# Layer 0's modulation vector: rows against columns, and the gate's third in another place

## The chip, the cores and the metric

The kernel runs on one core of a Trainium2 chip, in one launch. The metric is the device time of one execution in microseconds (us). The kernel before takes 2695.65 us (median of 3 runs, 2692.67 to 2707.01). The core has five engines that run side by side: TensorE (PE; its weight loads are listed apart as PEld), VectorE (DVE), ScalarE (ACT), GpSimd (POOL) and SyncE (SP), which here only issues DMAs. They are ordered by semaphores alone.

## What is computed

Two layers of a trunk over 1024 latent tokens and 256 context tokens, 1024 channels wide. What matters here is the head of each layer:

```python
silu_c, silu_cc = silu(c), silu(c_ctx)            # two vectors of 1024
mod_x = silu_c  @ w_ada[l] + b_ada[l]             # w_ada[l]: 1024 x 3072, float32
mod_c = silu_cc @ w_ada[l] + b_ada[l]
shift, scale, gate = split(mod, 3)                # 1024 each, for latent and for context tokens
h = rmsnorm(x, g_pre) * (1 + scale) + shift       # input of every projection of the layer
...                                               # projections, four branches, merge
x_new = x + gate * rmsnorm(y, g_post)             # at the very end of the layer
```

So shift and scale stand in front of everything that a layer does, and the gate is wanted only at its end, where it is read as a row (multiplied by `g_post` first).

## The kernel before

**Passes.** The work is four passes: layer 0 on the context tokens (`p.ctx`, `p.opens`), layer 0 on the latent tokens, and the same for layer 1. Only the first one calls `modulation`; layer 1's vector is made inside layer 0's merge and is not touched.

**Weights.** Projections, merge and output projection read their weights as units of 128 x 512 float32 through a ring of four slots. SP loads a unit into `w_raw` (L479), ACT rounds it to `w_hi` (`split_high`), POOL subtracts to get `w_lo` (L566), and PE multiplies hi x hi, hi x lo and lo x hi in float32r (`three`, L665). A slot can be loaded again when POOL is done with it and converted again when PE is, so at most four units are ahead of PE. SP issues its loads in program order: whatever SP waits for holds back the loads behind it.

**Modulation, before.** SP issues eight strips of `w_ada`, 128 rows of 3072 numbers (1536 KB) each, at most two ahead of what has landed (L504). They lie at the start of SBUF, where the normalized tokens `hT` lie later. On PE (`modulation`) the two silu vectors stand still: for each of the 8 strips the stationary operand is `sT[:, :, k]`, 128 x 2, and 512 columns of `w_ada` at a time move past it, six products per strip, into six banks of `ps` as two rows of 3072. These products are in plain float32. DVE then adds the bias to the six banks (rows of 2 x 512), multiplies the gate's part with `norm_post` (`mod_gate`), PE turns the 16 blocks of shift and scale into columns (L689), and DVE makes `modT` of them. ACT writes the gate row to a scratch tensor `gate_rows` in DRAM and waits until it has landed.

**Normalization.** For each of 8 blocks k of 128 channels: PE turns the tokens (`turn_tokens`, L697), DVE applies scale and shift (`norm_tmp`, L1759), ACT rounds to `hT_hi`, POOL (even k) or DVE (odd k) subtracts to get `hT_lo`. PE turns block k when DVE has done block k - 4.

**First projection.** `project(p, 6, True)` makes the tiles of 128 columns A_Q to A_Q + 3, A_K and A_V: two units and 24 matmuls of 128 x 256 for each tile. ACT moves each tile out, DVE splits the queries. Then come `turn_values`, four more tiles, and the attention.

Of the kernel before, what the change touches and what calls it, by code (L numbers as in the profile page):

```python
# [23 lines left out]
ALU = mybir.AluOpType  # L24
# [3 lines left out]
P = 128  # L28
D = 1024
KT = D // P  # L30
# [126 lines left out]
def trunk(nc, a, out):  # L157

    with ExitStack() as ctx:
        def at(name, shape, offset, dt=F32):  # L160
            words = int(np.prod(shape[1:])) * (1 if dt != BF16 else 0.5)
            assert SBUF_START + 4 * (offset + words) <= 229368, name
            return nc.alloc_sbuf_tensor_at(name, shape, dt, offset=SBUF_START + 4 * offset)
# [3 lines left out]
        Z = 16384  # L167
# [12 lines left out]
        def const(name, shape, dt=F32):  # L180
# [34 lines left out]
        w_ada = at("w_ada", [P, KT, 3 * D], 0)  # L215
        m_rows = at("mod_rows", [P, 3 * D], W)
        m_bias = at("mod_bias", [P, 3 * D], W + 3072)
        m_gpost = at("mod_gpost", [P, D], W + 6144)
        m_gate = at("mod_gate", [P, D], W + 7168)
# [12 lines left out]
        m_mask = at("mask_f32", [P, 2, P], W + 10240)  # L232

        n_sq = at("norm_square", [P, 4, 512], W + 14336)
        n_tmp = at("norm_tmp", [P, 4, 512], Z + 8192)
# [78 lines left out]
            "silu_c", "mod_rows", "mod_saved", "mod_cols", "gate_made", "log_exp", "log_one", "log_ln",  # L314
# [150 lines left out]
        def _(eng):  # L465
# [35 lines left out]
            def ada(layer, k):  # L501
                if k > 1:
                    eng.wait_ge(ada_in[k - 2], 16)
                eng.dma_start(w_ada[:, k, :], a["w_ada"][layer][k * P:(k + 1) * P, :]).then_inc(ada_in[k], 16)  # L504

            def modulation(p):
                for k in range(KT):
                    ada(p.layer, k)

            def fourier(p):  # L510
                if p.ctx:
# [30 lines left out]
            for p in passes:  # L542
                l = p.layer
                if not p.full:
                    tiles(l, A_K, 2)
                    tiles(l, R_K, 4)
                    continue
                tiles(l, A_Q, 2)
                if p.ctx:
                    modulation(p)  # L550
                tiles(l, A_Q + 2, F_U - 2)
                tiles(l, F_Z, 2)
                tiles(l, F_U, 2)
                fourier(p)
                for b in range(p.NB):
                    merge(p, b)
# [100 lines left out]
        def _(eng):  # L657
# [6 lines left out]
            def mm(dst, lhsT, rhs, start, stop):  # L664
                return eng.matmul(dst, lhsT, rhs, start=start, stop=stop)  # L665
# [10 lines left out]
                mm(dst, a_hi, b_lo, False, False)  # L676
                return mm(dst, a_lo, b_hi, False, stop)

            def modulation(l):
                eng.wait_ge(sem["silu_c"], tally.take("silu_c"))  # L680
                for k in range(KT):
                    eng.wait_ge(ada_in[k], 16)
                    for n in range(6):
                        ins = mm(ps[0:2, n, :], sT[:, :, k], w_ada[:, k, n * 512:(n + 1) * 512], k == 0, k == KT - 1)
                        if k == KT - 1:
                            ins.then_inc(sem["mod_rows"], tally.up("mod_rows"))
                eng.wait_ge(sem["mod_saved"], tally.take("mod_saved", 6))
# [374 lines left out]
            for p in passes:  # L1062
# [6 lines left out]
                    turn_values(p, R_V + 1, R_V)  # L1069
                    continue  # L1070
                if p.ctx:
                    modulation(p.layer)
                elif p.kept:
                    eng.wait_ge(sem["y_out"], tally.now("y_out"))
                norm(p)
# [2 lines left out]
                if p.kept:  # L1078
                    project(p, 2, True)
                    late_keys(passes[p.n - 1])  # L1080
                    project(p, 2)
                    late_states(passes[p.n - 1])
                    project(p, 2)
                else:
                    if p.done:
                        for name in ("hT_low", "hT_low_odd"):
                            eng.wait_ge(sem[name], tally.now(name))
                    project(p, 6, True)
                    if p.done:
                        eng.wait_ge(sem["y_out"], tally.now("y_out"))  # L1090
# [31 lines left out]
        def _(eng):  # L1122
# [52 lines left out]

            def modulation(p):
                l = p.layer
                small_tables(l)
                eng.dma_start(m_bias[0:2, :], a["b_ada"][l:l + 1, :].partition_broadcast(2).rearrange("p a n -> p (a n)")).then_inc(sem["small_in"], tally.up("small_in", 16))
                eng.dma_start(m_gpost[0:2, :], a["norm_post"][l:l + 1, :].partition_broadcast(2).rearrange("p a n -> p (a n)")).then_inc(sem["small_in"], tally.up("small_in", 16))  # L1180
# [363 lines left out]
            for p in passes:  # L1544
# [23 lines left out]
                tile_range(p, A_K, A_Z)  # L1568
                if not p.ctx:
                    values_high(p)  # L1570
                tile_range(p, A_Z, B_U)
                stage_end(eng, tally, "act")
                attention(p)
# [27 lines left out]
        def _(eng):  # L1601
# [76 lines left out]
            def modulation(p):  # L1678
                eng.wait_ge(sem["silu_c"], tally.take("silu_c"))
                for s in range(2):  # L1680
                    eng.tensor_copy(s4[:, :, s], sT[:, s, :]).then_inc(sem["dve_own"], tally.up("dve_own"))
                eng.wait_ge(sem["dve_own"], tally.now("dve_own"))
                for s in range(2):
                    tt(s4[:, :, 2 + s], sT[:, s, :], s4[:, :, s].bitcast(F32), ALU.subtract).then_inc(sem["dve_own"], tally.up("dve_own"))
                eng.wait_ge(sem["small_in"], tally.take("small_in", 16 * 6))
                for step in range(4):
                    log_gamma(step)
                scaled(p, 0)
                for n in range(6):
# [7 lines left out]
                for s in range(2):  # L1697
                    eng.tensor_copy(mod[:, s, 1, :], cols[:, 0:KT, s]).then_inc(sem["dve_own"], tally.up("dve_own"))
                    eng.scalar_tensor_tensor(mod[:, s, 0, :], cols[:, KT:2 * KT, s], 1.0, gpre[:, :],
                                                  ALU.add, ALU.mult).then_inc(sem["dve_own"], tally.up("dve_own"))  # L1700
                eng.wait_ge(sem["dve_own"], tally.now("dve_own"))

            def mean(p, b):

# [471 lines left out]
            for p in passes:  # L2176
# [42 lines left out]
                stage_end(eng, tally, "dve")  # L2219


INPUTS = ("x", "ctx", "w_ada", "b_ada", "norm_post", "w_in", "attn_sink", "ret_decay", "w_o_attn", "w_out")
TABLES = ("rope", "dft_x", "dft_c", "dft_head", "mask", "ident", "ret", "small")


# [23 lines left out]
```

## Time and profile before

| | |
|---|---|
| median of 3 runs | 2695.65 us |
| the profiled execution's own time | 2698.42 us |
| its span in the trace | 2696.3 us |
| PE busy | 94% of the span |
| mean granted TensorE clock | 0.978 |
| first matmul of the modulation | 12.45 us |
| end of the modulation's matmuls | 56.08 us |
| first matmul of the projection | 64.81 us |

All times of the trace count from the start of the span. A float32 product appears as two records of TensorE, each with its own weight load. A record's duration is longer than its share of the engine, as records overlap; what one costs is the step from one start to the next, or the length of a stretch over the number of its records. In "128*128 128x64" the first pair is the stationary operand, 128 rows by 128 columns, and 64 is the number of columns that move past it. The granted clock 1.00 is 2.4 GHz and 0.50 is 1.2 GHz.

### The profile page before, as it was taken

To read this page: it belongs to the slowest core of one execution; us is meant where nothing else is said; L and a number is where in the kernel's file an instruction comes from. 1 tells how busy PE (TensorE), PEld (TensorE's weight loads), DVE (VectorE), ACT (ScalarE), POOL (GpSimd) and SP (SyncE) were. 2 spreads that over 40 slices of the span, in tenths; PEclk is the share of its full clock that TensorE was granted. 3 is DMA by queue.
4 is the path that set the end of the run, shared out by engine and by line. 5 is a ranking of instruction groups with operands and counts; after the bars stand their busy time and mean duration, and the time that the engine had idled before them with its cause. 6 is when DMAs were issued, how large, how long until landed. Compare 5 with 4: busy or idle time off the path is not lost.

```text
span 2696.3 us, 39857 instructions
## 1 busy us (share of the span) xinstructions
PE 2544.5 (94%) x13081; PEld 2127.9 (79%) x13081; DVE 1143.2 (42%) x1668; ACT 1127.4 (42%) x2343; POOL 1238.1 (46%) x1008
## 2 busy tenths in 40 slices
PE   7887979999999899999999979999999899999997
PEld 2887977799888767777888867898888788888886
DVE  2443655387244333233244366492535233343332
ACT  2635543287211454434433343594214433343332
POOL 1566963222222268865555442222213455555553
PEclk9888999999999999999999999999999999999999
DMA  6345653100121155544433431001211333344333
GB/s 234 99 120 159 177 184 100 45 1 14 47 66 30 32 149 159 160 133 129 146 112 106 145 114 43 20 1 41 62 36 38 102 110 111 110 135 146 109 110 120
DMA packets 392345, 266.58 MB, mean 99 GB/s; under 512 B 16262, under 2 KB 361494, under 8 KB 390682
## 3 DMA queue, kind: packets, MB, share of 16 engines
q1 hardware_dynamic: 379552, 231.26, 28.9%
q10 hardware_dynamic: 12668, 33.67, 3.5%
q8 instruction: 76, 1.25, 0.2%
q14 instruction: 49, 0.40, 0.0%
HBM read 255.42 MB, written 9.45 MB: 98 GB/s over the span
## 4 chain that ended last, share of the span: by engine, by line
PE 79%; issue 8%; POOL 6%; DVE 4%; ACT 2%; DMA 1%; DVEq 0%; ACTq 0%; POOLq 0%; SPq 0%
PE ps L665 76%; POOL w_lo L566 6%; PE ps L824 2%; DVE softmax_stats L1873 1%; DVE a_probT_lo L1614 0%; DMA w_ada<-in_w_ada 0%; PE ps L764 0%; DVE r_prev L1970 0%; DVE a_out_sum L1614 0%; DVE norm_tmp L1759 0%; ACT a_prob L1302 0%; PE ps L810 0%; DVE proj_raw L1614 0%; DMA w_raw<-in_w_in 0%; PE ps L697 0%
## 5 line engine op out<-in xcount | busy, mean ns | idle before, releaser
L566 POOL TENSOR_TENSOR w_lo<-w_raw,w_hi 128x512 fp32r<-128x512 f32 x834 | 1134.1, 1371 | 1118.9 <-ACT w_hi L1134 1110.3
L665 PE MATMUL ps<-hT_hi,w_hi 128*128 128x512 f32 (+1 forms) x2528 | 949.9, 376 | 46.3 <-POOL w_lo L566 26.7
L1134 ACT ACTIVATE w_hi<-w_raw 128x512 fp32r<-128x512 f32 x834 | 517.7, 629 | 1019.3 <-PE ps L665 855.9
L665 PE MATMUL ps<-hT_hi,w_lo 128*128 128x512 f32 (+1 forms) x2528 | 934.9, 370 | 0.0
L665 PE MATMUL ps<-hT_lo,w_hi 128*128 128x512 f32 (+1 forms) x2528 | 934.8, 370 | 0.0
L665 PEld LDWEIGHTS ps<-hT_hi,w_hi 128*128 128x128 f32 x2528 | 484.4, 192 | 142.9 <-POOL w_lo L566 26.7
L665 PEld LDWEIGHTS ps<-hT_hi,w_lo 128*128 128x128 f32 x2528 | 484.1, 191 | 79.4
L665 PEld LDWEIGHTS ps<-hT_lo,w_hi 128*128 128x128 f32 x2528 | 485.2, 192 | 75.7
L1614 DVE TENSOR_TENSOR merge_tmp<-merge_tmp,ps 128x512 f32<-128x512 f32 (+1 forms) x160 | 101.4, 634 | 671.5 <-PE ps L665 418.7
L1614 DVE TENSOR_TENSOR merge_tmp<-merge_tmp 128x512 f32<-128x512 f32 (+1 forms) x120 | 172.4, 1437 | 4.1
L665 PE MATMUL ps<-yT_hi,w_hi 128*128 128x512 f32 (+1 forms) x400 | 148.3, 371 | 10.8 <-DVE yT_lo L1614 4.2
L1873 DVE TENSOR_REDUCE softmax_stats<-ps 128x1 f32<-128x641 f32 (+2 forms) x144 | 107.0, 744 | 103.8 <-PE ps L665 102.9
L665 PE MATMUL ps<-yT_lo,w_hi 128*128 128x512 f32 (+1 forms) x400 | 147.7, 369 | 0.0
L665 PE MATMUL ps<-yT_hi,w_lo 128*128 128x512 f32 (+1 forms) x400 | 147.6, 369 | 0.0
L665 PE MATMUL ps<-w_hi,total_hi 128*128 128x512 f32 x288 | 115.0, 399 | 6.3 <-POOL w_lo L566 5.5
L1614 DVE TENSOR_TENSOR a_probT_lo<-ps,a_probT_hi 128x512 fp32r<-128x512 f32 (+1 forms) x184 | 111.6, 611 | 6.3 <-ACT a_probT_hi L1314 3.4
L665 PE MATMUL ps<-w_hi,total_lo 128*128 128x512 f32 x288 | 113.6, 395 | 0.0
L665 PE MATMUL ps<-w_lo,total_hi 128*128 128x512 f32 x288 | 113.6, 394 | 0.0
L1302 ACT ACTIVATE a_prob<-ps,softmax_stats 128x641 f32<-128x641 f32 (+2 forms) x144 | 106.7, 741 | 16.2 <-DVE softmax_stats L1873 14.4
L597 POOL COPY a_one_over<-softmax_stats 128x128 f32<-128x128 f32 x64 | 18.8, 294 | 191.8 <-DVE softmax_stats L1883 191.8
L1314 ACT ACTIVATE a_probT_hi<-ps 128x512 fp32r<-128x512 f32 (+1 forms) x184 | 92.6, 542 | 10.5 <-PE ps L824 9.4
L665 PEld LDWEIGHTS ps<-yT_hi,w_hi 128*128 128x128 f32 x400 | 75.8, 190 | 24.6 <-DVE merge_tmp L1614 7.0
(252 smaller groups left out, 2879.1 us busy)
## 6 DMA issues: line engine op xcount, KB each, us to landing
w_raw<-in_w_in SPq DMA_DIRECT2D x512, 256.0 KB, 2.9
w_raw<-in_w_o_rest SPq DMA_DIRECT2D x120, 256.0 KB, 2.7
w_raw<-in_w_out SPq DMA_DIRECT2D x80, 256.0 KB, 2.6
w_ada<-in_w_ada SPq DMA_DIRECT2D x8, 1536.0 KB, 8.9
w_raw<-in_w_ada SPq DMA_DIRECT2D x48, 256.0 KB, 2.8
w_raw<-in_w_o_attn SPq DMA_DIRECT2D x40, 256.0 KB, 2.7
w_raw<-in_dft_x SPq DMA_DIRECT2D x32, 256.0 KB, 2.7
x_tile_first<-in_x ACTq DMA_DIRECT2D x8, 512.0 KB, 6.6
```

What stands on the lines that cost most here:

```text
L566: eng.tensor_tensor(w_lo[:, r, :], raw[:, r, :], w_hi[:, r, :].bitcast(F32), ALU.subtract).then_inc(sem["w_split"], tally.up("w_split"))
L597: eng.tensor_copy(over_cols[p.s][:, g % 2, :].rearrange("p (h d) -> p h d", d=HD), soft[:, heads_of(g), 2:3].to_broadcast([P, 2, HD])).the ...
L665: return eng.matmul(dst, lhsT, rhs, start=start, stop=stop)
L824: last = eng.transpose(dst[:, j, hh, :], prob[:, 2 * (g % 2) + hh, w], ident[:, :])
L1134: return eng.activation(dst, src, func, **kw)
L1302: eng.activation(prob[:, n % 4, 0:L + CTX + 1], s_view, ACT.Exp, bias=soft[:, k, 0:1], scale=1.0, accum_out=soft[:, k, 1:2]).then_inc(sem[ ...
L1314: eng.activation(pT_hi[:, 2 * c:2 * c + blocks, heads_of(g), :], turned_chunk(c, blocks), ACT.Copy).then_inc(sem[f"pT_high{c}"], tally.up( ...
L1614: return eng.tensor_tensor(dst, x, y, op)
L1873: eng.tensor_reduce(soft[:, n % 4, 0:1], view, AX.X, ALU.max, negate=True).then_inc(sem["max"], tally.up("max"))
```

## The change

SP loads `w_ada` in two parts: eight strips of shift and scale (2048 numbers wide, 1024 KB), at most three ahead, and eight strips of the gate (1024 wide, 512 KB) into a place of their own. The gate's strips 0 and 1 come right behind, strips 2 to 7 behind the units of tiles A_Q + 2 and A_Q + 3 in SP's order. On PE the weights stand still and the two silu vectors move: the stationary operand is a 128 x 128 block of `w_ada`, the moving one is 128 x 2, and each product gives 2 columns in bank 6 of `ps`; 16 blocks for each strip of shift and scale, 8 for each of the gate (bank 7). The gate's products stand elsewhere: strip 0 after the turning of block 5, strip 1 after block 7, strips 2 to 7 between the second and the third tile of the first projection. No rows have to be turned for shift and scale; the gate is turned into a row by one transpose after the six tiles, copied by ACT and written to `gate_rows`, and ACT does not wait for it to land. DVE adds biases in columns (128 x 16, 128 x 8). The context tokens are loaded before the small tables instead of after them.

```diff
-            def modulation(p):
+            def shift_and_scale(p):
                 for k in range(KT):
-                    ada(p.layer, k)
+                    if k > 2:
+                        eng.wait_ge(ada_in[k - 3], 16)
+                    eng.dma_start(w_ada[:, k, :], a["w_ada"][p.layer][k * P:(k + 1) * P, 0:2 * D]).then_inc(ada_in[k], 16)
+
+            def gate_columns(p, first, last):
+                for k in range(first, last):
+                    if k > 2:
+                        eng.wait_ge(ada_in[k - 3], 32)
+                    else:
+                        eng.wait_ge(ada_in[k + KT - 3], 16)
+                    eng.dma_start(w_ada_gate[:, k, :], a["w_ada"][p.layer][k * P:(k + 1) * P, 2 * D:3 * D]).then_inc(ada_in[k], 16)
...
                 tiles(l, A_Q, 2)
                 if p.ctx:
-                    modulation(p)
-                tiles(l, A_Q + 2, F_U - 2)
+                    shift_and_scale(p)
+                    gate_columns(p, 0, 2)
+                tiles(l, A_Q + 2, 2)
+                if p.ctx:
+                    gate_columns(p, 2, KT)
+                tiles(l, A_Q + 4, F_U - 4)
...
-            def modulation(l):
+            def modulation():
                 eng.wait_ge(sem["silu_c"], tally.take("silu_c"))
                 for k in range(KT):
                     eng.wait_ge(ada_in[k], 16)
-                    for n in range(6):
-                        ins = mm(ps[0:2, n, :], sT[:, :, k], w_ada[:, k, n * 512:(n + 1) * 512], k == 0, k == KT - 1)
...
-                for c in range(2 * KT):
-                    last = eng.transpose(ps[:, 6, 2 * c:2 * c + 2], m_rows[0:2, c * P:(c + 1) * P], ident[0:2, 0:2])
+                    for c in range(2 * KT):
+                        last = mm(ps[:, 6, 2 * c:2 * c + 2], w_ada[:, k, c * P:(c + 1) * P], sT[:, :, k],
+                                  k == 0 and c == 0, k == KT - 1 and c == 2 * KT - 1)
                 last.then_inc(sem["mod_cols"], tally.up("mod_cols"))
+
+            def gate_columns(first, last):
+                for k in range(first, last):
+                    eng.wait_ge(ada_in[k], 32)
+                    for c in range(KT):
+                        ins = mm(ps[:, 7, 2 * c:2 * c + 2], w_ada_gate[:, k, c * P:(c + 1) * P], sT[:, :, k],
+                                 k == 0 and c == 0, k == KT - 1 and c == KT - 1)
...
+            def gate_row():
+                eng.wait_ge(sem["gate_cols"], tally.take("gate_cols"))
+                eng.transpose(ps[0:2 * KT, 7, 0:P], m_gate[:, :, :], ident[:, :]).then_inc(sem["gate_turned"], tally.up("gate_turned"))
...
                         turn_tokens(p, b, k, k % 4)
+                        if p.opens and k in (5, 7):
+                            gate_columns((k - 5) // 2, (k - 3) // 2)
...
+                elif p.opens:
+                    project(p, 2, True)
+                    gate_columns(2, KT)
+                    project(p, 4)
+                    gate_row()
...
                 for step in range(3):
                     log_gamma(step)
-                tokens(p, 0)
                 squares(p, 0)
-                eng.wait_ge(sem["gate_made"], tally.take("gate_made"))
-                eng.dma_start(gate_rows[l], m_gate[0:2, :]).then_inc(sem["gate_out"], tally.up("gate_out", 16))
-                eng.wait_ge(sem["gate_out"], tally.now("gate_out"))
...
-                for n in range(6):
-                    eng.wait_ge(sem["mod_rows"], tally.take("mod_rows"))
-                    c = slice(n * 512, (n + 1) * 512)
-                    tt(m_rows[0:2, c], ps[0:2, n, :], m_bias[0:2, c], ALU.add).then_inc(sem["mod_saved"], tally.up("mod_saved"))
-                eng.wait_ge(sem["mod_saved"], tally.now("mod_saved"))
-                tt(m_gate[0:2, :], m_rows[0:2, 2 * D:3 * D], m_gpost[0:2, :]).then_inc(sem["gate_made"], tally.up("gate_made"))
                 eng.wait_ge(sem["mod_cols"], tally.take("mod_cols"))
...
+                for s in (1, 0):
+                    tt(m_sum[:, s, 0:2 * KT], cols[:, :, s], m_bias[:, 0:2 * KT], ALU.add).then_inc(sem["dve_own"], tally.up("dve_own"))
+                eng.wait_ge(sem["dve_own"], tally.now("dve_own"))
...
                 for t in range(4):
+                    if p.opens and t == 2:
+                        gate_columns()
```

## Rows read from the trace of the kernel before

**Rows 1.** The page: busy time of each engine, share of the span, instructions.
```profile
PE 2544.5 (94%) x13081; PEld 2127.9 (79%) x13081; DVE 1143.2 (42%) x1668; ACT 1127.4 (42%) x2343; POOL 1238.1 (46%) x1008
```
**Rows 2.** The chain that ended last, 0 to 160 us: start, us, what.
```profile
3.19 9.13 DMA w_ada<-in_w_ada
...
12.45 43.64 PE ps L665 x96
56.12 0.69 DVE mod_rows L1614
56.83 1.21 DVE mod_gate L1614
...
64.81 19.07 PE ps L665 x144
```
**Rows 3.** Timeline of PEld in the modulation: start, us, instruction, [idle before].
```profile
13.26 0.13 PEld L665 LDWEIGHTS ps<-w_ada,silu_cT 128*2 128x2 f32 x1 [0.72 <-issue]
14.11 0.13 PEld L665 LDWEIGHTS ps<-w_ada,silu_cT 128*2 128x2 f32 x1 [0.72 <-issue]
...
18.15 0.09 PEld L665 LDWEIGHTS ps<-w_ada,silu_cT 128*2 128x2 f32 x1 [0.34 <-issue]
18.58 0.09 PEld L665 LDWEIGHTS ps<-w_ada,silu_cT 128*2 128x2 f32 x1 [0.34 <-issue]
```
**Rows 4.** Timeline of PE and PEld, 181 to 202 us, first pass's retention.
```profile
181.33 1.00 PE L665 MATMUL ps<-r_v,r_kzeta 128*128 128x64 f32 x8
...
195.56 0.54 PEld L665 LDWEIGHTS ps<-r_v,r_scoresT 128*128 128x128 f32 x2
...
198.97 0.33 PEld L665 LDWEIGHTS ps<-hT_hi,w_hi 128*128 128x128 f32 x1
...
201.59 0.33 PE L665 MATMUL ps<-r_v,r_scoresT 128*128 128x64 f32 x2
```
**Rows 5.** Windows: stretch, length, busy (records) of PE, PEld, DVE, ACT, POOL; PEclk, DMA share, GB/s.
```profile
195.00:199.00 4.00, 4.00 (x21) 4.00 (x21) 0.00 (x0) 0.00 (x0) 0.00 (x0) 0.50 0.00 0
...
201.00:203.50 2.50, 2.48 (x21) 2.35 (x20) 0.00 (x0) 0.00 (x0) 0.00 (x0) 0.93 0.00 0
203.50:205.00 1.50, 0.50 (x3) 0.50 (x4) 0.48 (x2) 1.45 (x12) 0.00 (x0) 0.93 0.00 0
...
...
865.00:868.40 3.40, 3.40 (x17) 3.31 (x15) 0.00 (x0) 0.00 (x0) 0.00 (x0) 0.50 0.03 8
```
**Rows 6.** Groups by line and shape: weight loads, busy us, mean ns of one.
```profile
L665 PEld LDWEIGHTS ps<-r_v,r_kzeta 128*128 128x128 f32 x144 | 18.7, 191 | 1.3
L665 PEld LDWEIGHTS ps<-w_ada,silu_cT 128*2 128x2 f32 x96 | 8.3, 87 | 46.8 <-issue 46.8
```
**Rows 7.** Timeline of PE and PEld around the columns' transposes and the tokens' turning.
```profile
56.85 1.16 PE L689 MATMUL ps<-ident,mod_rows 2*128 2x2 f32 x16 [0.77 <-DVE mod_rows L1614]
...
59.54 0.20 PEld L697 LDWEIGHTS ps<-ident,x_tile 128*128 128x128 f32 x2 [0.25 <-DVE norm_tmp L1759]
```
**Rows 8.** Windows of the same kind: DMA rate in the modulation; clock at the projection's start.
```profile
20.00:24.00 4.00, 4.00 (x11) 0.77 (x9) 1.01 (x6) 2.08 (x6) 0.00 (x0) 1.00 0.99 422
...
67.00:68.00 1.00, 1.00 (x7) 1.00 (x7) 0.00 (x0) 0.16 (x1) 0.73 (x1) 0.50 0.00 0
68.00:69.00 1.00, 1.00 (x9) 1.00 (x9) 0.00 (x0) 0.47 (x1) 0.45 (x1) 0.88 0.00 1
```
**Rows 9.** Timeline of DVE and ACT between modulation and normalization.
```profile
58.05 0.17 DVE L1698 COPY modT<-ps 128x8 f32<-128x8 f32 x1
...
58.49 1.45 DVE L1759 TENSOR_SCALAR norm_tmp<-ps,modT 128x256 f32<-128x256 f32 x3
59.49 1.03 ACT L1134 ACTIVATE hT_hi<-norm_tmp 128x256 fp32r<-128x256 f32 x3 [21.60 <-DVE norm_tmp L1759]
```
**Rows 10.** Timeline of POOL and the page's DMA issues: KB each, us to landing.
```profile
66.45 1.28 POOL L566 TENSOR_TENSOR w_lo<-w_raw,w_hi 128x512 fp32r<-128x512 f32 x1 [1.55 <-ACT w_hi L1134]
...
x_tile_first<-in_x ACTq DMA_DIRECT2D x8, 512.0 KB, 6.6
```

More of the change, by code:

```diff
@@ L213, in trunk @@
         turned = at("rope_turned", [P, SEQ], W + 12288)
[L215 to L219, printed above, removed]
+        w_ada = at("w_ada", [P, KT, 2 * D], 0)
+        w_ada_gate = at("w_ada_gate", [P, KT, D], Z)
+        m_bias = at("mod_biasT", [P, 3 * KT], W + 256)
+        m_post = at("mod_postT", [P, KT], W + 280)
+        m_sum = at("mod_sum", [P, 2, 3 * KT], W + 288)
+        m_gate = at("mod_gateT", [P, 2, KT], W + 336)
+        m_gate_row = at("mod_gate_row", [P, P], W + 384)
         n_row = at("ada_row", [P, UNIT], Z + 3584)
@@ L231, in trunk @@
         x_tile = at("x_tile", [P, 4, D], W + 10240)
-        m_mask = at("mask_f32", [P, 2, P], W + 10240)
+        m_mask = at("mask_f32", [P, 2, P], W + 16384)
         n_sq = at("norm_square", [P, 4, 512], W + 14336)
@@ L1071, in _ @@
                 if p.ctx:
-                    modulation(p.layer)
+                    modulation()
                 elif p.kept:
@@ L1177, in modulation @@
                 l = p.layer
+                tokens(p, 0)
                 small_tables(l)
-                eng.dma_start(m_bias[0:2, :], a["b_ada"][l:l + 1, :].partition_broadcast(2).rearrange("p a n -> p (a n)")).then_inc(sem["small_in"], tally.up("small_in", 16))
-                eng.dma_start(m_gpost[0:2, :], a["norm_post"][l:l + 1, :].partition_broadcast(2).rearrange("p a n -> p (a n)")).then_inc(sem["small_in"], tally.up("small_in", 16))
+                eng.dma_start(m_bias[:, :], a["b_ada_cols"][l]).then_inc(sem["small_in"], tally.up("small_in", 16))
+                eng.dma_start(m_post[:, :], a["norm_post_cols"][l]).then_inc(sem["small_in"], tally.up("small_in", 16))
                 eng.wait_ge(sem["small_in"], tally.now("small_in"))
@@ L1183, in modulation, with gate_row @@
                     log_gamma(step)
-                tokens(p, 0)
                 squares(p, 0)
-                eng.wait_ge(sem["gate_made"], tally.take("gate_made"))
-                eng.dma_start(gate_rows[l], m_gate[0:2, :]).then_inc(sem["gate_out"], tally.up("gate_out", 16))
-                eng.wait_ge(sem["gate_out"], tally.now("gate_out"))
+            def gate_row(p):
+                eng.wait_ge(sem["gate_turned"], tally.take("gate_turned"))
+                act(m_gate_row[0:2 * KT, :], ps[0:2 * KT, 7, 0:P]).then_inc(sem["gate_saved"], tally.up("gate_saved"))
+                eng.wait_ge(sem["gate_saved"], tally.now("gate_saved"))
+                eng.dma_start(gate_rows[p.layer].rearrange("s (c p) -> (s c) p", p=P), m_gate_row[0:2 * KT, :]).then_inc(
+                    sem["gate_out"], tally.up("gate_out", 16))
             def tokens(p, b):
@@ L1570, in _ @@
                     values_high(p)
+                if p.opens:
+                    gate_row(p)
                 tile_range(p, A_Z, B_U)
@@ L1688, in modulation, with gate_columns @@
                 scaled(p, 0)
-                for n in range(6):
-                    eng.wait_ge(sem["mod_rows"], tally.take("mod_rows"))
-                    c = slice(n * 512, (n + 1) * 512)
-                    tt(m_rows[0:2, c], ps[0:2, n, :], m_bias[0:2, c], ALU.add).then_inc(sem["mod_saved"], tally.up("mod_saved"))
-                eng.wait_ge(sem["mod_saved"], tally.now("mod_saved"))
-                tt(m_gate[0:2, :], m_rows[0:2, 2 * D:3 * D], m_gpost[0:2, :]).then_inc(sem["gate_made"], tally.up("gate_made"))
                 eng.wait_ge(sem["mod_cols"], tally.take("mod_cols"))
                 cols = ps[:, 6, 0:4 * KT].rearrange("p (k s) -> p k s", s=2)
-                for s in range(2):
-                    eng.tensor_copy(mod[:, s, 1, :], cols[:, 0:KT, s]).then_inc(sem["dve_own"], tally.up("dve_own"))
-                    eng.scalar_tensor_tensor(mod[:, s, 0, :], cols[:, KT:2 * KT, s], 1.0, gpre[:, :],
+                for s in (1, 0):
+                    tt(m_sum[:, s, 0:2 * KT], cols[:, :, s], m_bias[:, 0:2 * KT], ALU.add).then_inc(sem["dve_own"], tally.up("dve_own"))
+                eng.wait_ge(sem["dve_own"], tally.now("dve_own"))
+                for s in (1, 0):
+                    eng.tensor_copy(mod[:, s, 1, :], m_sum[:, s, 0:KT]).then_inc(sem["dve_own"], tally.up("dve_own"))
+                    eng.scalar_tensor_tensor(mod[:, s, 0, :], m_sum[:, s, KT:2 * KT], 1.0, gpre[:, :],
                                                   ALU.add, ALU.mult).then_inc(sem["dve_own"], tally.up("dve_own"))
                 eng.wait_ge(sem["dve_own"], tally.now("dve_own"))
+            def gate_columns():
+                eng.wait_ge(sem["mod_gate_cols"], tally.take("mod_gate_cols"))
+                cols = ps[:, 7, 0:2 * KT].rearrange("p (k s) -> p k s", s=2)
+                for s in range(2):
+                    tt(m_sum[:, s, 2 * KT:3 * KT], cols[:, :, s], m_bias[:, 2 * KT:3 * KT], ALU.add).then_inc(sem["dve_own"], tally.up("dve_own"))
+                eng.wait_ge(sem["dve_own"], tally.now("dve_own"))
+                for s in range(2):
+                    ins = tt(m_gate[:, s, :], m_sum[:, s, 2 * KT:3 * KT], m_post[:, :])
+                    ins.then_inc(sem["gate_cols"], tally.up("gate_cols")) if s else ins.then_inc(sem["dve_own"], tally.up("dve_own"))
             def mean(p, b):
@@ L2219, in _ @@
                 stage_end(eng, tally, "dve")
-INPUTS = ("x", "ctx", "w_ada", "b_ada", "norm_post", "w_in", "attn_sink", "ret_decay", "w_o_attn", "w_out")
+INPUTS = ("x", "ctx", "w_ada", "w_in", "attn_sink", "ret_decay", "w_o_attn", "w_out")
 TABLES = ("rope", "dft_x", "dft_c", "dft_head", "mask", "ident", "ret", "small")
```

12 lines of the change are left out of this document (4 added, 8 removed).

## The prediction

> **What bounds the kernel now.** I read the page first: PE is busy 94% of the span [rows 1], so what is added to PE or taken from it counts wherever nothing else is waited for. Then the chain of waits over the first 160 us, for this is where the change lies. It runs through the first strip of `w_ada` until 12.32 us, then through nothing but the 96 records of the modulation, 43.64 us of PE without a break, two pieces of DVE, the normalization, and 144 records of the projection [rows 2]. The strips' landing ends no wait after the first: the modulation is bound by PE, and after it each piece hangs on the one before. So I price the change by when PE starts and ends each piece; a shift of the first projection shifts all that follows, since units are only four slots ahead.
>
> **The price of a record.** Before, a `w_ada` record moves 512 columns past a 128 x 2 operand and steps by 0.85 us at 13 to 14 us and by 0.43 at 18 [rows 3]. The doubling of one and the same form says that TensorE begins at 1.2 GHz and is granted 2.4 only after it has worked without a break.
> After, each record loads 128 x 128 and moves 2 columns. The nearest rows are the float32 records of the retention, which load 128 x 128 and move 64: 8 in 1.00 us at clock 1.00, of which the last takes 0.275, so (1.00 - 0.275) / 7 = 0.104, call it 0.107; and at clock 0.50, 16 of them from 195.56 to 198.97, 3.41 / 16 = 0.213 [rows 4, 5]. That this is the weight load and not the 64 columns I take from the loads' durations: 191 ns for 128 columns against 87 (some of them at the lower clock) for 2 [rows 6], so about 0.105 for 126 columns. Moving 2 columns instead of 64 therefore saves nothing. The bounds: from below the 16 transposes L689, which also load 128 columns and move 2: (1.16 - 0.197) / 15 = 0.064 at clock 1.00 [rows 7], doubled 0.128 at 0.50; from above a load that nothing overlaps, 0.33 at 0.50 (the single loads of [rows 4]). I take 0.107 and 0.213, since these rows have the same type, load and mode; a transpose is another mode.
>
> **Which clock.** In 195 to 199 us PE has no idle time, mostly of such records, and the clock stays 0.50; likewise in 865 to 868.4 [rows 5]. At 201.4 it was granted (0.93 over 201 to 203.5, its first 0.4 us at the half); the same records ran from 201.6 [rows 4], and some 0.2 us before 205 the grant was gone (0.93 over 203.5 to 205) [rows 5]. There half of each record's time still moved columns; here it is next to none. So I take 0.50 for the whole column stream, which starts on the lower clock anyway.
> The Trainium skill, "TensorE: Matmul & The Clock Gate", section "Why this matters for your kernels", says that keeping TensorE continuously busy brings it to the full clock. Read plainly, it would have the column stream at full clock, which is the first rival below. [rows 5] speak against it: there the engine was continuously busy and stayed at the half.
>
> **The change, part by part.** (a) Start. A strip has 512 KB less; at 422 GB/s [rows 8] that is 1.2 us, so PE starts at 12.45 - 1.2 = 11.2. Three strips are now under way at once instead of two: bounds 10 to 12.5.
> (b) Shift and scale: 8 strips x 16 blocks x 2 records = 256 x 0.213 = 54.5, against 43.6 before. A strip takes 32 x 0.213 = 6.8 us on PE and 1024 KB / 422 GB/s = 2.5 us to load, so loads stay hidden; the context tokens, moved ahead of the tables on ACT's queue, and the tables behind them have until 65 us instead of 56. End at 65.7, before 56.1: +9.6. The whole of the six added or moved small DMAs and their 4 to 5 us lies in that cover.
> (c) From the columns to the first shift. Before, 56.08 to 58.49 = 2.4 us: last bias row 0.69, gate product 1.21 (it kept DVE from `modT`, while PE did the transposes), four small pieces 0.44 [rows 2, 9]. After: two additions of 128 x 16, each some 0.15 as the `modT` pieces (0.17), together 0.3, and the same 0.44, 0.75 in all: -1.65. The first shift comes at 66.45, +8.0.
> (d) Normalization. ACT no longer waits for the gate row: `hT_hi` began at 59.49, 0.5 us after the first `norm_tmp` (1.45 / 3 each) was done [rows 9]. That would give 0.3, but PE now decides here: block 5 is turned 1.05 us after the first shift [rows 7, 9], ends at +1.5 at half clock (2 x 0.213), strip 0 of the gate takes 16 x 0.213 = 3.4 (+4.9), blocks 6 and 7 0.43 each (+5.8), strip 1 3.4 again (+9.2). Before, the projection began 64.81 - 58.49 = 6.3 after the first shift. So +2.9, and the projection starts at 75.7, +10.9.
> (e) Gate strips 2 to 7, between tiles 2 and 3: 6 x 16 = 96 records on PE, with nothing beside them that PE could do. At full clock 10.3, at half 20.4. In [rows 4, 5] the grant was gone at 204.8 when such records had begun at 201.6; I take 3.2 us at full clock (30 records) and 66 x 0.213 = 14.1: 17.3. Their landing: SP issues them behind the unit that waits for POOL's fourth `w_lo`, which comes 2.9 us after the projection's start (66.45 + 1.28 against 64.81) [rows 10]; with 6.6 us for 512 KB [rows 10] and three at once, strips 2 to 4 are there at +9.5 and 5 to 7 at +16, while PE arrives at +7.3 (16 records at 0.213 and 32 at 0.122, of which next) and would want strip 5 at +14 to +17: 0 to 3 us of waiting, taken as 0 as two full-rate rounds of 1.5 MB need 3.6 each. Behind them on SP wait the units from A_K on; PE wants the first of these after strip 7 and two more tiles, so nobody waits.
> (f) The clock after (e). The projection began before with 16 records at 0.213, from 64.81 to 68.24 (0.50 until 68, 0.88 over the next us [rows 8]), instead of (19.07 - 3.4) / 128 = 0.122, the other records' step [rows 2]: 1.5 us. It still does, and now tiles 3 to 6 do so again: +1.5, bounds 0 to 3.
> (g) The gate's transpose and the wait before it: DVE adds the gate while PE works on tile 3, ACT copies between tiles; +0.3 for one PE record. Queued behind DVE's wait are the query splits of tiles 3 and 4, which PE has not made by then. ACT's next wait for `gate_out` is in the merge, behind the retention, which stood at 181 to 199 us [rows 4].
> Sum: 10.9 + 17.3 + 1.5 + 0.3 = 30.0. On the profiled execution's 2698.42 (span 2696.3 and 2.1 around it) that gives 2728.4; this execution lies 2.8 above the median 2695.65, which gives 2725.7. Forecast 2726.
>
> **The rivals.** *Full clock in the column stream (not slower).* Place: PE from some 6 us after its start, the time that the grant took before at most (12.45 to 18 [rows 2, 3]); it decides if the stream alone brings the clock to 1.00 and holds it. 28 records at 0.213 are 6.0, 228 x 0.107 = 24.4, end 41.6; first shift 42.3, -16.2; strips 0 and 1 at 1.7 each fit into the normalization's 6.3; strips 2 to 7 10.3; +0.3; ACT's 0.3 back: -6.0, 2690. For it: no idle time on PE. Against: [rows 5].
> *Cheap loads.* If a load that moves 2 columns costs what it does in the transposes, 0.128 at half clock [rows 7]: 32.8 instead of 54.5, first shift 44.8, -13.7; strips 0 and 1 2.1 each, +0.6; strips 2 to 7 some 3.2 us at 0.064 and 46 x 0.128, 9.1; +1.8: -2.2, 2693. With full clock as well the strips' landing would bind: 11 MB at 422 GB/s end near 30, 25 earlier than before, and about 2676. For it: only 2 columns move. Against: the retention's step is that of the load.
> *Loads that nothing overlaps*: 0.33 for each record: 256 x 0.12 = 30.7 more, 4 in the normalization, 9 in (e): 2770. Against: in [rows 4] they overlap.
> *The gate isn't hidden, only moved* is no rival but part of my sum, 20.2 of it (d, e).
>
> **How the numbers follow.** Forecast 0.80, with its own range 2710 to 2750: start -1 to +1, a record up to 0.03 dearer at half clock (+11), (e) -7 to +6, (f) -1.5 to +1.5. Full clock 0.06, cheap loads 0.09 (of it 0.02 with full clock), loads without overlap 0.02; 0.03 for steps between 0.128 and 0.213, 2697 to 2710. A range from 2704 to 2750 leaves out under 2 in 10. What a measurement can tell from no change is 0.5%, 13.5 us: slower (over 2709) is the forecast, the dearer loads and a part of the steps between, 0.84; within 0.5% full clock and cheap loads, 0.13; faster 0.03.
>
> **What would show it.** Right: clock 0.50 in every window from 12 to 65 us, records of `w_ada` 0.213 apart, first shift near 66, projection near 76, 96 records between tiles 2 and 3 that take 15 to 20 us, the rest moved as a whole. Wrong: clock 1.00 in that stretch or records under 0.15 apart at 0.50; PE idle with a DMA of a gate strip as its releaser; a first shift before 58.

## The result: 1.1% slower, and the profile after

After the change the kernel takes 2729.01 us (median of 4 runs, 2721.65 to 2733.12), against 2694.82 for the kernel before in the same comparison (2692.67 to 2707.01): a ratio of 1.0113, 95% interval 1.0084 to 1.0142, which is 30.5 us with an interval of 23 to 38 (the two medians stand 34.2 apart). The profiled execution took 2729.61 with a span of 2727.5; the span before was 2696.3, so the two profiles lie 31.2 us apart.

The page of the kernel after, its line of busy times (columns as in [rows 1]):

```profile
PE 2574.0 (94%) x13354; PEld 2194.9 (80%) x13354; DVE 1136.7 (42%) x1667; ACT 1127.7 (41%) x2344; POOL 1238.7 (45%) x1008
```

PE is busy 29.5 us longer and the span is 31.2 longer, which points to work of PE and to hardly any waiting; the stages below bear it out. The chain of waits of the same kernel, 0 to 110 us (start, us, what), beside [rows 2]:

```profile
3.20 7.28 DMA w_ada<-in_w_ada
...
10.62 54.75 PE ps L676 x256
...
75.62 5.13 DMA w_ada_gate<-in_w_ada
...
80.79 29.33 PE ps L676 x156
```

The modulation is one block of PE again, of 54.75 us where it was 43.64. A DMA of a gate strip is new in the chain. The timeline of PE gives the stages (start, us, instruction, count, [idle before]):

```profile
10.62 54.75 PE L676 MATMUL ps<-silu_cT,w_ada 128*128 128x2 f32 x256 [10.62 <-DMA w_ada<-in_w_ada]
...
67.82 2.22 PE L676 MATMUL ps<-silu_cT,w_ada_gate 128*128 128x2 f32 x16
...
70.37 1.91 PE L676 MATMUL ps<-silu_cT,w_ada_gate 128*128 128x2 f32 x16
72.63 0.55 PE L676 MATMUL ps<-hT_hi,w_hi 128*128 128x256 f32 x1 [0.34 <-issue]
...
80.79 19.33 PE L676 MATMUL ps<-silu_cT,w_ada_gate 128*128 128x2 f32 x96 [0.95 <-DMA w_ada_gate<-in_w_ada]
99.98 0.56 PE L676 MATMUL ps<-hT_hi,w_hi 128*128 128x256 f32 x1
...
114.97 0.44 PE L790 MATMUL ps<-ident,proj_raw 128*128 128x128 f32 x2 [0.42 <-ACT proj_raw L1165]
...
210.25 1.00 PE L676 MATMUL ps<-r_v,r_kzeta 128*128 128x64 f32 x8
```

The last two, the first turning of the values and the first product with `r_kzeta`, are marks that both kernels have. The first turning of the values stood here in the kernel before (its timeline of PE):

```profile
84.40 0.44 PE L764 MATMUL ps<-ident,proj_raw 128*128 128x128 f32 x2 [0.53 <-ACT proj_raw L1134]
```

So the delay is there by 115 us: +30.6 at the values. Behind that it wavers: +28.9 at the retention (181.33 in [rows 4]), +25.6 at the first product with `f_head`, of a later branch (217.4 before, 243.0 after), +31.2 at the end. What follows turns on the clock, in the windows of the kernel after (columns as in [rows 5]):

```profile
20.00:30.00 10.00, 10.00 (x48) 10.00 (x49) 0.00 (x0) 0.00 (x0) 0.00 (x0) 1.00 1.03 407
...
68.60:70.40 1.80, 1.80 (x18) 1.80 (x18) 1.66 (x5) 0.83 (x2) 0.78 (x2) 1.00 0.00 0
70.40:72.00 1.60, 1.60 (x18) 1.60 (x16) 1.47 (x4) 0.83 (x2) 0.74 (x2) 1.00 0.00 0
72.00:75.40 3.40, 3.06 (x15) 3.00 (x16) 0.43 (x1) 1.05 (x2) 1.43 (x2) 0.50 0.00 0
...
80.80:84.00 3.20, 3.20 (x22) 3.20 (x22) 0.72 (x2) 0.48 (x1) 1.33 (x2) 0.73 0.91 280
84.00:90.00 6.00, 6.00 (x30) 6.00 (x30) 0.00 (x0) 0.00 (x0) 0.00 (x0) 0.50 1.01 324
100.00:106.10 6.10, 6.10 (x29) 6.10 (x30) 1.61 (x6) 1.87 (x5) 1.28 (x1) 0.50 0.01 3
106.10:114.00 7.90, 7.90 (x67) 7.90 (x67) 3.79 (x6) 5.87 (x12) 6.41 (x5) 1.00 0.47 133
```

The first window is a trap. Its clock column says 1.00, but 48 records in 10 us are 0.21 each, the step of [rows 4] at clock 0.50. The same form with strips of the gate gives 30 records in the 6 us from 84 on, and there the column says 0.50. The column holds 1.00 until the first change that the trace records, here a rise at 68.6, where the steps go from 0.213 to 0.107. The kernel before shows the same in its window of 13 to 14 us, where a record stepped by 0.85; at 20 to 24 us, with steps of 0.43, the column says 1.00 too [rows 3, 8].

```profile
13.00:14.00 1.00, 1.00 (x2) 0.13 (x1) 0.00 (x0) 0.00 (x0) 0.00 (x0) 1.00 0.88 326
```

Ahead of the first recorded change the clock is read from the steps of one and the same form of record, not from this column. The group of the weight loads says it as well (columns as in [rows 6]): 333 ns each, over all 256, as for the single loads at clock 0.50 in [rows 4].

```profile
L676 PEld LDWEIGHTS ps<-silu_cT,w_ada 128*128 128x128 f32 x256 | 54.7, 333 | 10.6 <-issue 10.6
```

The tables that moved behind the context tokens on ACT's queue took longer than I had counted. Three lines of the timeline of DVE, and one of the DMA issues of 12 to 15 us (KB, us to landing):

```profile
35.17 0.17 DVE L1664 TENSOR_SCALAR log_tmp<-decay 128x8 f32<-128x8 f32 x1 [25.06 <-DMA mod_postT<-in_norm_post_cols]
...
44.56 1.42 DVE L1764 TENSOR_SCALAR x_tile<-x_tile,norm_stats 128x1024 f32<-128x1024 f32 x2
...
66.12 1.45 DVE L1805 TENSOR_SCALAR norm_tmp<-ps,modT 128x256 f32<-128x256 f32 x3
```
```profile
mod_postT<-in_norm_post_cols ACTq DMA_DIRECT2D x1, 4.0 KB, 22.5
```

A table of 4 KB landed 22.5 us after its issue. It cost nothing here, for DVE and ACT had the tokens scaled at 46 us and PE was busy until 65.4; in faster variants below it becomes the wait that ends last.

### The profile page after: what moved, and what is told of

Read it like the earlier page. It is cut to its first block, busy times and chain, and to the rows that moved or that the text cites. A ratio compares the mean times of both kernels' runs of the same rounds, so it can differ in the third digit from the quotient of the medians.

```text
span 2727.5 us, 40377 instructions
## 1 busy us (share of the span) xinstructions
PE 2574.0 (94%) x13354; PEld 2194.9 (80%) x13354; DVE 1136.7 (42%) x1667; ACT 1127.7 (41%) x2344; POOL 1238.7 (45%) x1008
## 3 DMA queue, kind: packets, MB, share of 16 engines
q1 hardware_dynamic: 380704, 231.27, 28.9%
## 4 chain that ended last, share of the span: by engine, by line
PE 77%; issue 9%; POOL 7%; DVE 4%; ACT 2%; DMA 0%; POOLq 0%; DVEq 0%; ACTq 0%; SPq 0%
PE ps L676 74%; POOL w_lo L577 7%; PE ps L850 2%; DVE softmax_stats L1919 1%; DVE x_post L2218 0%; DVE a_probT_lo L1652 0%; PE ps L721 0%; PE ps L790 0%; DMA w_ada<-in_w_ada 0%; DVE r_prev L2016 0%; DVE a_out_sum L1652 0%; ACT a_prob L1338 0%; PE ps L836 0%; DVE proj_raw L1652 0%; DVE x_post L1764 0%
## 5 line engine op out<-in xcount | busy, mean ns | idle before, releaser
L676 PEld LDWEIGHTS ps<-hT_hi,w_hi 128*128 128x128 f32 x2528 | 485.0, 192 | 142.6 <-POOL w_lo L577 27.9
L676 PEld LDWEIGHTS ps<-yT_hi,w_hi 128*128 128x128 f32 x400 | 75.7, 189 | 25.3 <-DVE merge_tmp L1652 7.0
```

## The experiments

The theory under test (A in the expectations) is that of the prediction: a column record costs its 128 x 128 weight load, the stream stays at half clock by itself, and the gate's records are added to the path. Against it stand: that the moved columns or the number of records cost the time, that the new places and orders of the loads do, and that the gate is hidden. Each kernel was timed beside the kernel before, whose median lay between 2692.6 and 2695.3 in these comparisons, so the ratio tells more than the medians do. "End" is that ratio times the median before; "values" is the first turning of the values in the profiled execution, as its distance from 84.40.

| kernel | median us | ratio (95%) | end, us | values, us |
|---|---|---|---|---|
| after | 2729.0 | 1.0113 (1.0084 to 1.0142) | +30.5 | +30.6 |
| wide64 | 2722.9 | 1.0102 (1.0066 to 1.0138) | +27.5 | +30.1 |
| wide128 | 2697.0 | 1.0008 (0.9988 to 1.0028) | +2.2 | -1.5 |
| nogate | 2723.6 | 1.0094 (1.0061 to 1.0127) | +25.3 | +22.0 |
| rows_plain | 2698.8 | 1.0012 (0.9995 to 1.0028) | +3.2 | +2.5 |
| nogate_early | 2705.7 | 1.0056 (1.0036 to 1.0077) | +15.1 | +9.0 |
| rows_plain_early | 2691.5 | 0.9988 (0.9973 to 1.0003) | -3.2 | -1.7 |
| rows_tiled_early | 2683.0 | 0.9959 (0.9943 to 0.9976) | -11.0 | -14.0 |
| rows_tiled_two | 2676.5 | 0.9942 (0.9925 to 0.9958) | -15.6 | -19.4 |

The last two columns show that the start carries through: what a variant gains or loses at the values it has at the end, within the interval in all but nogate_early, whose interval begins at +9.7.

**wide64: move 32 times as many columns past each block.** The pair of silu columns is repeated 32 times; the gate's products likewise.

```diff
-  last = mm(ps[:, 6, 2 * c:2 * c + 2], w_ada[:, k, c * P:(c + 1) * P], sT[:, :, k],
...
+  last = mm(ps[:, 5 + c // 8, c % 8 * 64:(c % 8 + 1) * 64], w_ada[:, k, c * P:(c + 1) * P],
+            sT[:, :, k].unsqueeze(1).to_broadcast([P, 32, 2]), k == 0 and c % 8 == 0, k == KT - 1 and c % 8 == 7)
...
```

Expected: 

> The changed kernel with the silu pair repeated 32 times, so that each w_ada block (shift, scale and gate) has 64 columns moving past it instead of 2; same result, wider in PSUM. Theory A (the step is the weight load, 256 cycles, and the clock stays at 1.2 GHz because next to nothing moves): half of each step now moves columns, as in the retention, which stayed at the half clock; 256 records still take 54 to 55 us and the time stays at 2729, within 0.4%. Theory B (the step is the load plus what moves): 64 columns add 0.05 to 0.1 us to each of 384 records, 2750 to 2765. If 64 columns are enough for the full clock: modulation near 31 us, about 2700.

The timeline of PE in wide64, and two windows of it (columns as above):

```profile
10.21 54.85 PE L676 MATMUL ps<-silu_cT,w_ada 128*128 128x64 f32 x256 [10.21 <-DMA w_ada<-in_w_ada]
...
80.24 20.70 PE L676 MATMUL ps<-silu_cT,w_ada_gate 128*128 128x64 f32 x96 [2.50 <-DMA w_ada_gate<-in_w_ada]
```
```profile
20.00:30.00 10.00, 10.00 (x49) 10.00 (x49) 0.00 (x0) 0.00 (x0) 0.00 (x0) 1.00 1.02 407
...
80.24:83.00 2.76, 2.76 (x13) 2.76 (x14) 0.00 (x0) 0.00 (x0) 0.32 (x1) 0.51 0.98 365
```

54.85 against 54.75 us: 62 columns more in each of 256 records cost nothing. The record is its weight load, and the clock stayed at the half. The gate's 96 records take 20.70 instead of 19.33 us because they are at the half from their start here (0.51 over 80.24 to 83).

**wide128: the same with 128 columns.** The edit is that of wide64 with 64 repeats.

```diff
-  last = mm(ps[:, 6, 2 * c:2 * c + 2], w_ada[:, k, c * P:(c + 1) * P], sT[:, :, k],
...
+  last = mm(ps[:, 4 + c // 4, c % 4 * 128:(c % 4 + 1) * 128], w_ada[:, k, c * P:(c + 1) * P],
+            sT[:, :, k].unsqueeze(1).to_broadcast([P, 64, 2]), k == 0 and c % 4 == 0, k == KT - 1 and c % 4 == 3)
...
```

Expected: 

> The same with 128 columns moving past each block. Theory A: moving takes as long as the load, the engine's columns never stop, the clock is granted some 3 to 7 us in and holds; records then step by 0.107 to 0.12: modulation 54.7 to about 31 us, gate strips 2 to 7 19.3 to about 11, no new half-clock stretch behind them (-2.7), strips 0 and 1 unchanged: 2729 - 24 - 8 - 3 = 2694 (2688 to 2704), although 64 times as many columns move. Theory B (load plus columns, clock no matter): 0.1 to 0.2 us more for each of 384 records, 2770 to 2800. Theory C (PE waits for the strips' landing and the clock is no matter): 2729.

The timeline of PE in wide128, and two windows:

```profile
10.88 31.85 PE L676 MATMUL ps<-silu_cT,w_ada 128*128 128x128 f32 x256 [10.88 <-DMA w_ada<-in_w_ada]
43.41 2.06 PE L721 MATMUL ps<-ident,x_tile 128*128 128x128 f32 x12 [0.68 <-DVE x_tile L1764]
...
58.35 12.48 PE L676 MATMUL ps<-silu_cT,w_ada_gate 128*128 128x128 f32 x96 [2.45 <-DMA w_ada_gate<-in_w_ada]
```
```profile
15.00:17.00 2.00, 2.00 (x12) 2.00 (x11) 0.00 (x0) 0.00 (x0) 0.00 (x0) 1.00 1.01 416
17.00:19.00 2.00, 2.00 (x19) 2.00 (x19) 0.00 (x0) 0.00 (x0) 0.00 (x0) 1.00 1.01 414
```

The same 256 loads with 64 times the columns of the change take 31.85 us instead of 54.75. From 17 us on 19 records fall into 2 us, against 12 in the 2 us ahead of it, though the clock column is 1.00 in both: this is the full clock, and with it the step is some 0.11, close to the 0.107 that the prediction took for it. So the lower clock is what makes the column form dear. At full clock the change comes out even (1.0008), and PE now waits for the tokens (`x_tile`), since the late tables are no longer covered.

**nogate: no products for gate strips 0 to 6.** Only strip 7's 16 records are left, so the gate's values are wrong by what is left out; the strips are loaded as in the changed kernel.

```diff
   eng.wait_ge(ada_in[k], 32)
+  if k < KT - 1:
+      continue
   for c in range(KT):
...
-                k == 0 and c == 0, k == KT - 1 and c == KT - 1)
+                c == 0, k == KT - 1 and c == KT - 1)
```

Expected: 

> The changed kernel without the products of the gate's strips 0 to 6 (the gate is then made of strip 7 alone); loads, waits, DVE, ACT and the gate's row stay. Theory A (the gate's records stand on PE's path, nothing hides them): 32 records in the normalization, 3 to 4 us of which some 2 are on the path, and 80 of the 96 records between tiles 2 and 3, 16 us, and most of the half-clock stretch behind them, 2 us: 2729 - 20 = 2709 (2704 to 2713). Rival (the gate's new place hides it, the whole loss is shift and scale): 2729.

The timeline of PE and the chain of waits in nogate:

```profile
72.04 0.39 PE L676 MATMUL ps<-hT_hi,w_hi 128*128 128x256 f32 x1 [2.43 <-DVE norm_tmp L1807]
...
88.52 3.55 PE L676 MATMUL ps<-silu_cT,w_ada_gate 128*128 128x2 f32 x16 [8.97 <-DMA w_ada_gate<-in_w_ada]
```
```profile
76.48 6.52 DMA w_ada_gate<-in_w_ada
...
83.02 5.36 DMA w_ada_gate<-in_w_ada
```

A miss: 2723.6 was measured. Without the products PE waits 8.97 us for strip 7, and two rounds of strips stand in the chain. Taking out the work uncovered a second limit just behind it, the strips' landing, which the products had hidden. The run still gives one number: without strips 0 and 1 among the transposes the projection starts at 72.04, after a wait of 2.43 us for the normalization, and with them at 72.63. Their 32 records cost the path 0.6 us there, and 0.3 by the end of the second tile (79.55 against 79.84).

**nogate_early: the same products left out, and the gate's strips loaded right behind shift and scale.** This takes the landing away too, so that the products' price shows.

```diff
-     gate_columns(p, 0, 2)
- tiles(l, A_Q + 2, 2)
- if p.ctx:
-     gate_columns(p, 2, KT)
- tiles(l, A_Q + 4, F_U - 4)
+     gate_columns(p, 0, KT)
+ tiles(l, A_Q + 2, F_U - 2)
```

Expected: 

> The kernel without the products of the gate's strips 0 to 6, and with all eight strips of the gate loaded right behind shift and scale. Theory A2 (without the products PE waits 9 us for strips 5 to 7, which SP issues late, behind the unit and behind strips 2 to 4; with both gone the gate's full price shows): against the changed kernel 96 - 16 records and the half-clock stretch go, 2729 - 20 = 2709 (2704 to 2713), 14 below the run without the products alone. Rival (the products cost little because the clock behind them falls anyway): 2720 to 2725, as in that run.

The timeline of PE in nogate_early:

```profile
79.44 1.84 PE L673 MATMUL ps<-silu_cT,w_ada_gate 128*128 128x2 f32 x16
...
93.44 0.44 PE L789 MATMUL ps<-ident,proj_raw 128*128 128x128 f32 x2 [0.42 <-ACT proj_raw L1164]
```

No wait is left ahead of the gate's records, and the values come 21.5 us earlier than in the changed kernel. That is what the gate's products, their landing and the clock behind them cost on the path there, some two thirds of the +30.6. At the end the two ratios put it at 15.4, each with an interval of 5 to 8 us to either side, which does not exclude 21.5. The other 9 us at the values are mostly those of the shift and scale.

**rows_plain: the changed kernel's places with products in rows.** `w_ada` moves past a standing silu of 32 columns again, 512 of its columns a record, and DVE and PE turn the rows; loads and the gate's place stay as in the changed kernel. It tells the form from the place.

```diff
-  for c in range(2 * KT):
-      last = mm(ps[:, 6, 2 * c:2 * c + 2], w_ada[:, k, c * P:(c + 1) * P], sT[:, :, k],
...
+  for c in range(4):
+      last = mm(ps[0:32, 2 + c, :], s_wide[:, k, :], w_ada[:, k, c * 512:(c + 1) * 512],
...
```

Expected: 

> The changed kernel with its loads and its places, but the products in rows as before: 32 silu columns stand still, w_ada moves past in 512 (shift, scale) and 256 (gate) columns, one product at a time; rows are copied by DVE and turned by four (gate: two) transposes of 128 x 128. Theory A (the form costs, not the place): 64 records of 0.43, 27 us and 3 for the first us at half clock, end near 41, copies 2.7, first shift 46 to 47, bound then by the tables that land near 35; strips 0 and 1 of the gate 1.7 each, strips 2 to 7 10.3 at full clock: about 12 us won ahead, 11 lost behind: 2694 (2688 to 2702), that is 30 to 40 under the changed kernel and no gain over the one before. Rival (SP's new order or the place between the tiles costs as well): 2705 or more.

The timeline of PE in rows_plain:

```profile
10.29 29.71 PE L679 MATMUL ps<-w_ada,silu_wide 128*32 128x512 f32 x64 [10.29 <-DMA w_ada<-in_w_ada]
47.30 1.12 PE L704 MATMUL ps<-ident,mod_rows 128*128 128x128 f32 x4 [7.29 <-DVE mod_rows L1673]
...
63.42 10.55 PE L679 MATMUL ps<-w_ada_gate,silu_wide 128*32 128x256 f32 x48 [1.29 <-DMA w_ada_gate<-in_w_ada]
```

A ratio of 1.0012: with rows in the very same places 27 of the 30.5 us are gone. So it is the form that costs; for the split, the order of the loads and the gate's place together +3.2 us are left, with an interval of -1.3 to +7.5. PE now waits 7.29 us, as DVE copies the rows only after the tokens, which wait for the late tables: the order of the loads costs something once the modulation is short.

**rows_plain_early: rows, the tables ahead of the tokens on ACT's queue, the gate's strips right behind the others.**

```diff
- tokens(p, 0)
  small_tables(l)
...
+ tokens(p, 0)
...
-     gate_columns(p, 0, 2)
...
+     gate_columns(p, 0, KT)
...
```

Expected: 

> Products in rows, one at a time, in the changed kernel's places; small tables issued ahead of the context tokens again, all gate strips loaded right behind shift and scale. Theory (the run in rows had its tables at 34 us and so its normalized tokens and row copies at 47): modulation ends at 40 as there, copies 2.7, turning 0.5, first shift 44.5 instead of 49.2; no wait for gate strips (1.3): about 6 us less, 2693 (2688 to 2698). Rival (the tables were covered): 2699.

The timeline of PE in rows_plain_early:

```profile
10.76 30.09 PE L676 MATMUL ps<-w_ada,silu_wide 128*32 128x512 f32 x64 [10.76 <-DMA w_ada<-in_w_ada]
43.76 1.11 PE L701 MATMUL ps<-ident,mod_rows 128*128 128x128 f32 x4 [2.92 <-DVE mod_rows L1670]
...
59.28 10.55 PE L676 MATMUL ps<-w_ada_gate,silu_wide 128*32 128x256 f32 x48
```

The wait for a gate strip is gone, and that for the rows is down from 7.29 to 2.92 us, the four copies themselves; the ratio of 0.9988 has an interval that still holds 1.

**rows_tiled_early: four column groups of TensorE at once.** The standing silu has 32 columns, a quarter of the 128 of a `w_ada` block; the four products of a strip go to PSUM partitions 0, 32, 64 and 96, the gate's likewise. So DVE copies the rows in one piece instead of four.

```diff
-  last = mm(ps[0:32, 2 + c, :], s_wide[:, k, :], w_ada[:, k, c * 512:(c + 1) * 512],
+  last = mm(ps[32 * c:32 * c + 32, 5, :], s_wide[:, k, :], w_ada[:, k, c * 512:(c + 1) * 512],
...
```

Expected: 

> The same, but the four products of a strip go to four column groups of the array, PSUM partitions 0, 32, 64 and 96 of one bank, so that they can run beside each other; one copy instead of four. If the four overlap fully: 64 records take a quarter of 27 us, PE waits for the strips (last near 31 us), first shift near 35, gate strips 2 to 7 2.6 to 5 us instead of 10.5: about 20 us under the run in rows, 2678 (2672 to 2685), faster than both kernels. If they do not overlap: 2693 as the run without groups. If moving 32-column groups counts little for the clock, half clock in the modulation as well: still bound by the strips, 2 to 4 us more.

The timeline of PE in rows_tiled_early, one piece of its chain, and one line of DVE:

```profile
27.93 1.93 PE L676 MATMUL ps<-w_ada,silu_wide 128*32 128x512 f32 x8 [1.52 <-DMA w_ada<-in_w_ada]
39.94 1.11 PE L701 MATMUL ps<-ident,mod_rows 128*128 128x128 f32 x4 [10.08 <-DVE mod_rows L1670]
...
55.17 2.80 PE L676 MATMUL ps<-w_ada_gate,silu_wide 128*32 128x256 f32 x48
```
```profile
11.86 16.60 DMA mod_postT<-in_norm_post_cols
```
```profile
28.48 0.17 DVE L1682 TENSOR_SCALAR log_tmp<-decay 128x8 f32<-128x8 f32 x1 [18.26 <-DMA mod_postT<-in_norm_post_cols]
```

A ratio of 0.9959, faster than both kernels. The gate's 48 records take 2.80 us instead of 10.55, 3.8 times less, with a clock column of 1.00 over both stretches; the shift and scale end at 29.9 instead of 40.9, now paced by the strips' landing. The Trainium skill, "TensorEngine Tiling (Array Packing)", section "Theoretical Speedup", gives up to 4 times for a small dimension of up to 32; the 3.8 here agree with it. 5 us of what was expected are missing: the tables landed 16.6 us after their issue, and PE waits 10.08 us for DVE, which copies the rows only behind the tokens' scaling (until 39.3).

**rows_tiled_two: at most two strips of shift and scale under way.**

```diff
-  if k > 2:
-      eng.wait_ge(ada_in[k - 3], 16)
+  if k > 1:
+      eng.wait_ge(ada_in[k - 2], 16)
```

Expected: 

> The run in rows with four column groups, but at most two strips of shift and scale under way at once, as before, instead of three. That run's first shift at 41.8 hung on the small tables, which landed 16.6 us after their issue (28.5) behind the strips; in the kernel before, with two strips of 1536 KB under way, they landed by 16.7. If the depth of the strips' queue sets it: tables by 18 to 22 us, logarithms and squares done by 33, first shift 35 to 37, 5 to 7 us less: 2677 (2672 to 2681), unless the strips themselves come later (last one near 30 so far). If the tables wait because of the context tokens or their own small rows: first shift stays at 41 to 42, 2683.

One line of DVE in rows_tiled_two, one of its DMA issues of 5 to 14 us, and its chain:

```profile
18.24 0.17 DVE L1682 TENSOR_SCALAR log_tmp<-decay 128x8 f32<-128x8 f32 x1 [8.02 <-DMA mod_postT<-in_norm_post_cols]
```
```profile
mod_postT<-in_norm_post_cols ACTq DMA_DIRECT2D x1, 4.0 KB, 6.4
```
```profile
27.24 5.96 DMA w_ada<-in_w_ada
33.25 1.98 PE ps L676 x8
```

A ratio of 0.9942, the fastest here. With one transfer less under way the tables are there at 18.24 instead of 28.48; the last strip comes later (33.2 against 27.9), and the first shift all the same 3.9 us earlier, at 37.87. That is 0.9 later than the latest that was expected, as the last strip now ends the wait.

## Why the prediction was right, step by step

Forecast 2726 in a range of 2704 to 2750; 2729.0 was measured. On the profiled execution's own time the sum gave 2728.4, against 2729.61. The place (PE, at half clock, at the start of layer 0) and the rivals' fall are shown by the runs. That the sum came so close (30.0 us for 30.5) is luck: some of the terms were off, and their errors cancel.

- **(a), (b) Start and modulation.** Right, to 0.6 us: start 10.62 for 11.2, 256 records in 54.75 for 54.5, end 65.37 for 65.7. Full clock in the column stream fell by the step of 0.21, cheap loads by the same step, loads that nothing overlaps too, since a load of 333 ns every 214 must overlap. wide64 and wide128 show the two halves of the reason apart: the load is the price, and the clock doubles it. The ground for the half clock was thin, though: stretches of 4 and 3.4 us [rows 5] had to stand for one of 54.75, and at 201.4, behind the first of them and some records of the projection, the full clock came. The Trainium skill, "TensorE: Matmul & The Clock Gate", section "Why this matters for your kernels", advises keeping TensorE continuously busy to get to the full clock. Here 54.75 us with no idle time between the records did not bring it; the measurement decides.
- **The tables.** I had given them 4 to 5 us; they took 22.5. The conclusion, that the cover holds, was right only because the cover was 30 us long. Wherever the modulation became shorter (wide128, the rows) this was the next wait, as said above.
- **(c) To the first shift.** 0.75 us forecast, 65.37 to 66.12 measured.
- **(d) Normalization.** Mis-sized: +2.9 forecast, +0.2 measured (first shift to projection 6.51 us, before 6.32). I had both gate strips at half clock, 3.4 us each. The clock rose at 68.6, within strip 0 and behind 12 transposes of 128 columns, and the strips took 2.2 and 1.9 us. nogate shows that most of that lay where PE would have waited for the normalization anyway. At 72 the clock fell again: the projection began at half clock, as it had before.
- **(e) Gate strips 2 to 7.** 17.3 forecast; 0.95 of waiting for strip 2 and 19.33 of work measured. Two terms were off. I had set the wait at 0 where the bound was 3, for strip 5; the wait was for strip 2. My own figures had strips 2 to 4 landing at +9.5, 2.2 us behind PE's arrival at +7.3, which I overlooked; measured were +8.1 and +7.2. And I had 3.2 us at full clock, but it fell at about 82.3, 1.5 us in: 0.73 over 80.8 to 84, then 0.50.
- **(f) The clock behind the gate.** 1.5 forecast, 2.7 measured. Tile 3 begins at 0.50 and stays there until 106.1, 29 records at 0.213 instead of 0.120: 29 x 0.093.
- **(g)** could not be told from nothing.

Measured together: the projection's start +7.8, the gate 0.95 and 19.2 (80.79 to 99.98), the clock 2.7, which is 30.7 against the +30.6 at the values. Steps (a) to (d) came out 3.1 lower than forecast, (e) and (f) 4 higher.

Two signs listed as showing the prediction wrong did appear. One is a clock column of 1.00 in the modulation. The mistake lies in the sign: that column cannot be read ahead of the first recorded change. The steps beside it, listed there as well, were 0.213. The other is PE idle with a DMA of a gate strip as its releaser, 0.95 us of it: the term (e) had at 0, too small to change the cause. Of the signs for it, the projection near 76 did not come, it began at 72.63 (d).

Open: why the distance between the profiles falls to 25.6 us at `f_head` and is 31.2 at the end is not traced. What brings the full clock at 128 moved columns and not at 64 is not shown by these runs. Nor do they explain the 0.064 us of the transposes L689, the prediction's lower bound, which also load 128 columns. Nor was it tried to move the column form's gate to a place where PE would otherwise wait.

## What to carry to other kernels

Before you let the large operand stand still, price a record by its weight load, and look in the trace for a stretch of just such records to see the clock that they run at: here a form that moves a 256th of the columns per record took 11 us longer for two thirds of the product. When work is taken out or made faster, look for the next wait right behind it (a strip's landing, a late table): it took most of nogate's gain and 10 us of PE's time in rows_tiled_early. And with a standing operand of 32 columns, four column groups at once gave here what the change of form did not.

## What was not expected of the hardware

- Records of one weight load of 128 columns and 2 or 64 moving columns stayed at half clock over 54.75 and 54.85 us without a gap; with 128 columns moved per load, the full clock came within some 6 us of the start (10.88 to 17).
- A small transfer on one queue took long while large ones were under way on another: 4 KB landed after 22.5 us with three strips of 1 MB under way and the tokens ahead of it on its own queue, after 16.6 us with the tokens behind it (rows_tiled_early), and after 6.4 us with two strips instead of three, the one thing that rows_tiled_two changes.
- The profile's clock column showed 1.00 until the first recorded change, though the steps were those of the half clock (0.213 in the kernel after until 68.6, 0.85 in the kernel before at 13 to 14 us).
